# A long convolution by DFT products, split by frequency residues modulo 8, in a fused hybrid layer

## Chip, cores and metric

The kernel runs on one core of a Trainium2 chip. The metric is the time of one execution on the device in microseconds (us), the median of several runs. Times inside an execution are counted from the start of the profiled span.

## The reference

One layer of a hybrid backbone on 128 context tokens and 512 latent tokens, model width 1024, all in float32. The layer has adaLN modulation, a projection, a gated long convolution (Hyena, order 2, 512 channels) beside a retention mixer (4 heads), an output projection, and a mixture of 16384 tiny experts (PEER). The change touches the long convolution alone:

```
def _long_conv(u, k, bias):
    L = u.shape[1]
    uf = jnp.fft.rfft(u.astype(F32), n=2 * L, axis=1)
    kf = jnp.fft.rfft(k, n=2 * L, axis=0)
    y = jnp.fft.irfft(uf * kf[None], n=2 * L, axis=1)[:, :L]
    return (y + u.astype(F32) * bias.astype(F32)).astype(u.dtype)

    z = x1 * _long_conv(v, k[:, 0], fbias[0])
    z = x2 * _long_conv(z, k[:, 1], fbias[1])
```

The filter k of each order comes from a small MLP over positions and an exponential window; it has a forward and a backward half, each of length L. For the latent tokens L is 512, for the context tokens 128.

## The kernel before, in words

The work is written out by hand for each engine, in order, with semaphores. Products go to eight PSUM banks in a ring: each product has a ticket t, `free_bank(pe, t)` waits until the user eight tickets earlier has been read, `filled(eng, t)` waits for the product, `frees` and `readout` mark and await its reading. A program-wide list (`conv_order`) numbers the tickets in the order in which TensorE makes them.

The convolution runs in four stages: context order 1 and 2 (one block of 128 tokens), latent order 1 and 2 (four blocks). Tokens lie on partitions, the 512 channels are the columns. In a latent stage

* `filters(sg, o)`: TensorE makes eight products (four blocks, forward and backward half) of the MLP's hidden state `hid` with `w4`; VectorE multiplies them by the window (L1167, L1168) and writes their sum `he` and difference `ho` (L1174, L1175). The even and the odd filter are enough for the real and imaginary part of its spectrum.
* frequency products: for each of four groups f of 128 frequencies, the cosine matrix times `he` (j = 0), the sine matrix times `ho` (j = 1), both times the input `U[:, b, 0, :]` (j = 2, 3), each a sum over four token blocks; for f = 0 also one row for the last frequency (j = 4). That is 17 products of four matmuls, 68.
* ScalarE copies the filter's spectrum out of the banks with its weight into `Ps`, `Qs`, `Pn` (L788 to L797), two buffers in turn.
* VectorE multiplies the spectra: four products (L1190 to L1193), a difference and a sum into `Rr` and `Ri` (L1196, L1197), and counts `spectrum_ready`.
* when all four groups are there, TensorE makes the four inverse products, each a sum over four groups of `Rr` and of `Ri`: 32 matmuls. VectorE multiplies each by the gate and writes the new `U[:, b, 0, :]` (L1204).

Together 100 matmuls in an order. Each float32 matmul of 128 x 128 by 128 x 512 appears in the trace as two passes (all are issued in `product`, L1496). The filters of the next stage are made by TensorE between a stage's frequency products and its inverse products, and by VectorE ahead of its L1204 steps, in the stage before the one that needs them.

Around it: the matrices (`dftl`) are loaded by GpSimd's queue ahead of the convolution. GpSimd waits for the tenth `spectrum_ready` (the last) and then loads `hyg` and X again; after the last inverse product it loads the modulation rows and the keys. SP's queue loads weight tiles of 2 MB into three slots of `W` in the order of a list; ahead of the convolution it has issued one tile of `peer_wq` (number `W_QP`), and the next waits until the output projection has used its slot. Behind the convolution ScalarE sums squares (L802), VectorE normalises (L1211), and TensorE does the output projection and the expert queries (L1735, the first use of the `peer_wq` tile).

Of the kernel before, what the change touches and what calls it, by code (L numbers as in the profile page):

```python
# [25 lines left out]
ALU = mybir.AluOpType  # L26
# [3 lines left out]
P = 128  # L30
# [29 lines left out]
PI_SAFE = 3.1415925  # L60
FLOAT_LOW = -3.0e38


def shape_constants():
# [5 lines left out]
    for name, L in (("lat", NLAT), ("ctx", P)):  # L70
        t = np.arange(L, dtype=f8)
        ang = 2.0 * np.pi * ((t[:, None] * t[None, :]) % (2 * L)) / (2 * L)
        c, s = np.cos(ang), np.sin(ang)
        s[:, 0] = (-1.0) ** t
        nt = L // P
        out["dft_" + name] = np.concatenate([
            m.reshape(nt, P, L).transpose(1, 0, 2).reshape(P, nt * L) for m in (c, s, s.T)], axis=1)
# [36 lines left out]
def build_trunk_layer(nc, io):  # L114

    ctx = ExitStack()
    with ctx:
# [92 lines left out]
        dftl = seg(DA, 0, 6 * D, "p (m t n) -> p m t n", m=3, t=4)  # L210
        Ps = [seg(TA, 0, 512), seg(TA, 512, 512)]
        Qs = [seg(TA, 1024, 512), seg(TA, 1536, 512)]
# [4 lines left out]
        ho = seg(RA, 9728, 2048, "p (t n) -> p t n", t=4)  # L217
        Rr = seg(HA, 0, 2048, "p (t n) -> p t n", t=4)
# [4 lines left out]
        hyg = seg(TA, 3072, 512)  # L223
# [124 lines left out]
        for n, (sg, o) in enumerate(STAGES):  # L348
            conv_order += [("freq", sg, o, f, j) for f in range(SEGS[sg][1]) for j in range(5 if f == 0 else 4)]
            if n + 1 < len(STAGES):  # L350
                s2, o2 = STAGES[n + 1]
                conv_order += [("filt", s2, o2, t, d) for t in range(SEGS[s2][1]) for d in range(2)]
            conv_order += [("inv", sg, o, t) for t in range(SEGS[sg][1])]
# [8 lines left out]
        def t_inv(s, o, t):  # L362
            return conv_ticket["inv", s, o, t]

# [55 lines left out]
        def readout(eng, t):  # L420
# [8 lines left out]
            yhy_ready x1_ready ss2_ready var2_ready sd2_ready h2_ready keys_loaded topk_done pair_ready exp_done  # L429
# [138 lines left out]
        def _(g):  # L568
# [37 lines left out]
            g.dma_start(dftl, io["dft_lat"].rearrange("p (m t n) -> p m t n", m=3, t=4)).then_inc(s["dft_loaded"], 16)  # L606
# [52 lines left out]
        def _(act):  # L659
# [1232 lines left out]
```

## Time and profile before

| what | value |
|---|---|
| median of 3 runs | 2414.05 us (2413.19 to 2414.65) |
| profiled execution, its own time | 2418.46 us |
| its span, first to last instruction | 2416.5 us |
| mean granted TensorE clock | 0.911 |
| latent convolution in the span | from 441.5 to 632.8 us |

PE is TensorE's matmuls, PEld its weight loads, DVE is VectorE, ACT ScalarE, POOL GpSimd, SP the engine that issues most DMAs. In a row, "out<-in" names the tiles written and read and xN counts instructions. Time is read stage by stage: a busy share over the whole span mixes stages with different limits. The granted clock is a share of full speed; TensorE has two levels, 1.2 and 2.4 GHz.

### The profile page before, as it was taken

To read this page: it belongs to the slowest core of one execution; us is meant where nothing else is said; L and a number is where in the kernel's file an instruction comes from. 1 tells how busy PE (TensorE), PEld (TensorE's weight loads), DVE (VectorE), ACT (ScalarE), POOL (GpSimd) and SP (SyncE) were. 2 spreads that over 40 slices of the span, in tenths; PEclk is the share of its full clock that TensorE was granted. 3 is DMA by queue.
4 is the path that set the end of the run, shared out by engine and by line. 5 is a ranking of instruction groups with operands and counts; after the bars stand their busy time and mean duration, and the time that the engine had idled before them with its cause. 6 is when DMAs were issued, how large, how long until landed. Compare 5 with 4: busy or idle time off the path is not lost.

```text
span 2416.5 us, 19753 instructions
## 1 busy us (share of the span) xinstructions
PE 2098.1 (87%) x6734; PEld 1218.4 (50%) x6734; DVE 1521.1 (63%) x3350; ACT 277.6 (11%) x604; POOL 936.9 (39%) x811
## 2 busy tenths in 40 slices
PE   6999898899887998989755556989999999999996
PEld 2433654343373443434354445656666666666663
DVE  1485623332227999999989995656555665565545
ACT  2101212100111111111111110000000000000000
POOL 1000000000000676777436664545555555555531
PEclk9999998999899899999855557999999999999998
DMA  8145311000441899999689889999999999999983
GB/s 283 61 171 181 132 35 70 0 0 3 152 172 45 316 385 337 346 336 340 228 283 332 322 320 327 403 383 408 409 408 395 408 408 408 408 406 400 402 334 136
DMA packets 192754, 658.04 MB, mean 272 GB/s; under 512 B 16143, under 2 KB 32730, under 8 KB 183120
## 3 DMA queue, kind: packets, MB, share of 16 engines
q0 software_dynamic: 114672, 419.73, 46.5%
q1 hardware_dynamic: 77984, 237.06, 25.7%
q8 instruction: 54, 0.88, 0.1%
q14 instruction: 44, 0.36, 0.0%
HBM read 636.76 MB, written 19.97 MB: 272 GB/s over the span
## 4 chain that ended last, share of the span: by engine, by line
PE 55%; DVE 31%; DMA 10%; issue 2%; ACT 2%; SPq 0%; DVEq 0%; ACTq 0%; PEldq 0%
PE bank L1496 22%; PE bank L1830 15%; PE bank L1844 15%; DMA W<-in_peer_ut 8%; DVE RA L1334 4%; DVE RA L1407 3%; DVE HA L1455 3%; DVE TA L1424 2%; DVE W L1334 2%; DMA W<-in_w_ada 2%; DVE HA L1454 2%; DVE TA L1241 1%; DVE TA L1252 1%; DVE DA L1244 1%; PE bank L1735 1%
## 5 line engine op out<-in xcount | busy, mean ns | idle before, releaser
L653 POOL DMA_INDIRECT RA<-in_peer_u,RA x256 | 379.5, 1483 | 432.3 <-DVE sml L1407 377.2
L1830 PE MATMUL bank<-RA,W 128*128 128x256 f32 x2048 | 460.1, 384 | 36.2 <-DMA W<-in_peer_ut 36.2
L1830 PEld LDWEIGHTS bank<-RA,W 128*128 128x128 f32 x2048 | 392.7, 192 | 121.6 <-issue 36.2
L1844 PE MATMUL bank<-W,HA 128*128 128x512 f32 x1024 | 449.6, 592 | 0.0
L1424 DVE SCALAR_TENSOR_TENSOR TA<-RA,row_gates,TA 128x1024 f32<-128x1024 f32 x254 | 327.1, 1288 | 1.7
L1407 DVE CUSTOM_DVE_ANT_0 RA<-RA,HA 128x1024 f32<-128x1024 f32 x256 | 311.9, 1218 | 0.1
L1844 PEld LDWEIGHTS bank<-W,HA 128*128 128x128 f32 x1024 | 194.6, 190 | 218.5 <-issue 215.2
L653 POOL DMA_INDIRECT RA<-in_peer_v,RA x256 | 249.0, 973 | 118.9 <-issue 77.1
L1818 PE MATMUL bank<-HA 128*128 128x128 f32 x512 | 138.5, 452 | 117.0 <-DVE HA L1455 117.0
L1818 PEld LDWEIGHTS bank<-HA 128*128 128x128 f32 x512 | 119.7, 311 | 135.9 <-DVE HA L1455 126.9
L634 POOL DMA_INDIRECT RA<-in_peer_u,RA x86 | 106.6, 1239 | 199.5 <-DVE RA L1288 116.4
L1496 PE MATMUL bank<-W,HA 128*128 128x512 f32 x320 | 141.5, 603 | 5.2 <-ACT HA L699 5.2
L1496 PE MATMUL bank<-RA,DA 128*128 128x512 f32 (+1 forms) x272 | 120.4, 604 | 8.3 <-DVE RA L1175 7.5
L1783 PE MATMUL bank<-RA,W 128*128 128x512 f32 x240 | 123.1, 609 | 3.9 <-PE bank L1763 3.9
L611 POOL DMA_DIRECT2D TA<-in_hy_norm_g x1 | 0.6, 560 | 310.5 <-DVE HA L1197 310.5
L1496 PE MATMUL bank<-HA,W 128*128 128x128 f32 (+1 forms) x384 | 106.7, 437 | 0.0
L1763 PE MATMUL bank<-DA 128*128 128x512 f32 x176 | 87.4, 629 | 18.8 <-DVEq L1349 10.1
L1334 DVE CUSTOM_DVE_ANT_0 RA<-RA,HA 128x1024 f32<-128x1024 f32 x86 | 102.1, 1223 | 2.6 <-DMA RA<-in_peer_u,RA 1.4
L1496 PEld LDWEIGHTS bank<-W,HA 128*128 128x128 f32 x320 | 61.2, 193 | 83.1 <-issue 77.7
L1468 DVE TENSOR_TENSOR HA<-DA 128x512 f32<-128x512 f32 x21 | 14.6, 694 | 136.2 <-PE bank L1844 112.5
L1468 DVE TENSOR_TENSOR HA<-DA,TA 128x512 f32<-128x512 f32 x22 | 15.2, 693 | 134.4 <-PE bank L1844 134.4
L1763 PE MATMUL bank<-W,DA 128*128 128x512 f32 x168 | 82.1, 617 | 12.5 <-DVEq L1349 7.4
(260 smaller groups left out, 2302.0 us busy)
## 6 DMA issues: line engine op xcount, KB each, us to landing
W<-in_peer_ut SPq DMA_DIRECT2D x64, 1024.0 KB, 12.2
W<-in_peer_v SPq DMA_DIRECT2D x64, 1024.0 KB, 9.0
W<-in_w_ada SPq DMA_DIRECT2D x12, 2048.0 KB, 9.3
W<-in_peer_wq SPq DMA_DIRECT2D x8, 2048.0 KB, 10.4
cells<-W SPq DMA_DIRECT2D x8, 2048.0 KB, 9.5
W<-in_w_in SPq DMA_DIRECT2D x7, 2048.0 KB, 12.6
W<-in_w_out SPq DMA_DIRECT2D x4, 2048.0 KB, 8.4
DA<-cells SPq DMA_DIRECT2D x8, 1024.0 KB, 19.7
```

Source lines behind the costliest of these rows:

```text
L634: g.indirect_dma_start(out=pu[n % PSLOTS], out_offset=None, in_=io["peer_u"], in_offset=bass.IndirectOffsetOnAxis(ap=IDXP[:, n // TOPK, n ...
L653: g.indirect_dma_start(out=rows[n % RSLOTS], out_offset=None, in_=io["peer_u" if what == "dot" else "peer_v"], in_offset=bass.IndirectOffs ...
L1334: V.tensor_tensor_reduce(out=pu[n % PSLOTS], in0=pu[n % PSLOTS], in1=H2[:, 0, :], scale=1.0, scalar=0.0, op0=ALU.mult, op1=ALU.add, accum_ ...
L1407: V.tensor_tensor_reduce(out=urow[n % RSLOTS], in0=urow[n % RSLOTS], in1=H2[:, 1 + n // P, :], scale=1.0, scalar=0.0, op0=ALU.mult, op1=AL ...
L1424: V.scalar_tensor_tensor(acc, v, w, acc, ALU.mult, ALU.add).then_inc(s["vrow_used"], 1)
L1455: V.tensor_scalar(hot2[i], iota[:, :], keyT[1][:, t:t + 1], keyT[2][:, t:t + 1], ALU.is_equal, ALU.mult).then_inc(s["hot_ready"], 1)
L1496: ins = MM(out, l, r, start=(i == 0), stop=(i == len(pairs) - 1))
L1763: ins = MM(ps[:, :], diag[n % DSLOTS], pv[n % PSLOTS][:, j * 512:(j + 1) * 512], start=(k == 0), stop=(k == PSTEP - 1))
L1783: ins = MM(ps[:, :], w[:, k, c], h2T[:, k, 1:NB, :], start=(k == 0), stop=(k == KD - 1))
L1818: MM(bank[4 + g % 4][:, t % 4 * P:(t % 4 + 1) * P], hot2[t % 8], hot1[t % 8], start=True, stop=True).then_inc(s["cell_filled"], 1)
L1830: ins = MM(ps[:, a * ND * P:(a + 1) * ND * P], utile[p % 3][:, a, k, :], h2T[:, k, 1 + NG:NB, :], start=(k == 0), stop=(k == KD - 1))
L1844: ins = MM(bank[2 * b + j][:, :], act_w[p % 2][:, a, b * P:(b + 1) * P], vtile[p % 3][:, a, j * 512:(j + 1) * 512], start=(p == 0 and a == ...
```

## The change

The 512 frequencies of a latent stage are grouped by their residue modulo 8 instead of by 128 in a row. Group 0 holds the multiples of 4 (8r and 8r+4), groups 1, 2 and 3 hold 8r+1, 8r+2 and 8r+3. With the four token blocks x0 to x3 of an operand first folded (sums and differences, with a factor of the root of one half), each group needs two matmuls instead of four in each product. `fold` makes those, in place and into four extra blocks, on VectorE: once for the input, once for `he`, once for `ho`. Forward: 17 products of two matmuls, 34. Inverse: four products for the even frequencies (8 matmuls), which VectorE combines with four sums, and four products for groups 1 and 3 (16 matmuls), to which VectorE adds the even part. 58 matmuls in an order.

The order of work changes too. A latent stage's frequency products are made filter side first (j = 0, 1, 4), then input side (j = 2, 3). VectorE makes the second latent order's filters, and folds them, ahead of the first order's multiplications; they overwrite `he` and `ho`, so VectorE waits for the first order's filter-side products. `Ps` and `Qs` get four buffers each, which lie with the folded input in slot 0 of `W`; the load of the first `peer_wq` tile therefore waits for the last spectrum. The matrices shrink from 6144 to 4608 columns. The context stages compute as before.

```diff
+        Ps = [seg(TA, 0, 512), seg(TA, 512, 512), seg(W, 2048, 512), seg(W, 2560, 512)]
+        Qs = [seg(TA, 1024, 512), seg(TA, 1536, 512), seg(W, 3072, 512), seg(W, 3584, 512)]
+        ut4 = [seg(W, 512 * i, 512) for i in range(4)]
...
+        folds = [([m[:, t, :] for t in range(4)], extra) for m, extra in ((he, het4), (ho, hot4))]
+        folds += [([U[:, 1 + t, 0, :] for t in range(4)], ut4)]
+        def folded(which, g):
+            x, y = folds[which]
+            return ((x[0], y[0]), (x[1], y[2]), (x[2], y[1]), (x[3], y[3]))[g]
...
# sync
+                if n == W_QP:
+                    sp.wait_ge(s["spectrum_ready"], 10)
...
# scalar
+                    if n_freq:
+                        act.wait_ge(s["spectrum_ready"], n_freq)
                     for f in range(nt):
-                        if n_freq >= 2:
-                            act.wait_ge(s["spectrum_ready"], n_freq - 1)
...
# vector, in filters()
+                if sg == 1 and o == 1:
+                    dve.wait_ge(s["z_ready"], 2)
+                    dve.wait_ge(s["u_folded"], 1)
+                    for g in range(4):
+                        filled(dve, t_freq(1, 0, g, 0))
+                        filled(dve, t_freq(1, 0, g, 1))
...
+            E = V
+            def fold(which, done):
+                (x0, x1, x2, x3), (b, d, i1, i3) = folds[which]
+                E.tensor_tensor(b, x1, x3, ALU.add)
+                link(E.tensor_tensor(d, x1, x3, ALU.subtract))
+                E.scalar_tensor_tensor(x1, d, HALF_ROOT, x0, ALU.mult, ALU.add)
+                E.scalar_tensor_tensor(x3, d, -HALF_ROOT, x0, ALU.mult, ALU.add)
+                E.scalar_tensor_tensor(i1, b, HALF_ROOT, x2, ALU.mult, ALU.add)
+                link(E.scalar_tensor_tensor(i3, b, HALF_ROOT, x2, ALU.mult, ALU.subtract))
+                link(E.tensor_tensor(x0, x0, x2, ALU.add))
+                E.scalar_tensor_tensor(x2, x2, -2.0, x0, ALU.mult, ALU.add).then_inc(s[done], 1)
...
+                if sg == 1:
+                    fold(2, "u_folded")
+                    if o == 0:
+                        filters(1, 1)
+                        dve.wait_ge(s["filt_ready"], n_filt)
+                        fold(0, "filt_folded")
+                        fold(1, "filt_folded")
...
-                if n + 1 < len(STAGES):
+                if sg == 0:
                     filters(*STAGES[n + 1])
+                    if o == 1:
+                        dve.wait_ge(s["filt_ready"], n_filt)
+                        fold(0, "filt_folded")
+                        fold(1, "filt_folded")
...
+                dve.wait_ge(s["spectrum_ready"], n_freq)
+                ev, od, second, turned = (filled(dve, t_even(o, i)) for i in range(4))
+                V.tensor_copy(tt4[0], second[:, :])
+                link(V.tensor_copy(tt4[1], turned[:, :]))
+                dve.sem_inc(bank_freed[t_even(o, 2) % 8], 1)
+                dve.sem_inc(bank_freed[t_even(o, 3) % 8], 1)
+                V.tensor_tensor(tt4[2], ev[:, :], tt4[0], ALU.subtract)
+                V.tensor_tensor(tt4[3], od[:, :], tt4[1], ALU.subtract)
+                link(V.tensor_tensor(tt4[0], ev[:, :], tt4[0], ALU.add))
+                link(V.tensor_tensor(tt4[1], od[:, :], tt4[1], ALU.add))
...
+                    ti = t_inv(1, o, t)
+                    frees(V.tensor_tensor(tt4[t], filled(dve, ti)[:, :], tt4[t], ALU.add), ti)
+                    readout(dve, ti)
+                    V.tensor_tensor(U[:, b0 + t, 0, :], tt4[t], U[:, b0 + t, 1 + o, :], ALU.mult).then_inc(s["z_ready"], 1)
...
# tensor
+            for o in range(2):
+                pe.wait_ge(s["filt_folded"], 2 * o + 2)
+                for g in range(4):
+                    for j in (0, 1, 4) if g == 0 else (0, 1):
+                        forward(o, g, j)
+                if o == 0:
+                    filters(1, 1)
+                pe.wait_ge(s["u_folded"], o + 1)
+                for g in range(4):
+                    forward(o, g, 2)
+                    forward(o, g, 3)
+                pe.wait_ge(s["spectrum_ready"], 6 + 4 * o)
+                even = [[(EVEN, Rr, 0), (EVEN + 1, Ri, 0)], [(EVEN + 2, Rr, 0), (EVEN + 3, Ri, 0)],
+                        [(SECOND, Rr, 2), (SECOND + 1, Ri, 2)], [(SECOND, Ri, 2), (SECOND + 2, Rr, 2)]]
+                for i in range(4):
+                    product(free_bank(pe, t_even(o, i))[:, :], t_even(o, i), [(dftl[:, m, :], y[:, g, :]) for m, y, g in even[i]])
+                for t in range(4):
+                    m = ODD + 4 * t
+                    product(free_bank(pe, t_inv(1, o, t))[:, :], t_inv(1, o, t),
+                            [(dftl[:, m, :], Rr[:, 1, :]), (dftl[:, m + 1, :], Ri[:, 1, :]),
+                             (dftl[:, m + 2, :], Rr[:, 3, :]), (dftl[:, m + 3, :], Ri[:, 3, :])])
```

## Rows read from the trace of the kernel before

**Rows 1.** The page's first line.

```profile
span 2416.5 us, 19753 instructions
```

**Rows 2.** Chain that ended last, the latent convolution: start us, us, what.

```profile
440.88 0.61 DVE RA L1175
...
441.53 96.25 PE bank L1496 x216
537.78 0.83 issue
538.61 58.91 PE bank L1496 x136
...
601.51 30.57 PE bank L1496 x64
...
632.11 0.70 DVE RA L1204
```

**Rows 3.** Waits from 385 to 700: total us, times, longest.

```profile
DVE TA L1190 <- PE bank L1496: 58.6, 6, 9.9
...
DVE RA L1204 <- PE bank L1496: 45.6, 7, 10.1
```

**Rows 4.** Timeline of TensorE, several stretches: start us, us, instructions, idle before.

```profile
403.83 7.33 PE L1496 MATMUL bank<-RA,X 128*128 128x512 f32 x10 [3.43 <-DVE RA L1175]
...
441.53 61.53 PE L1496 MATMUL bank<-RA,DA 128*128 128x512 f32 x136 [7.47 <-DVE RA L1175]
...
510.05 27.73 PE L1496 MATMUL bank<-HA,DA 128*128 128x512 f32 x64
538.61 58.89 PE L1496 MATMUL bank<-RA,DA 128*128 128x512 f32 x136 [0.83 <-issue]
601.51 30.56 PE L1496 MATMUL bank<-HA,DA 128*128 128x512 f32 x64 [4.00 <-DVE HA L1197]
...
665.73 8.79 PE L1735 MATMUL bank<-RA,W 128*128 128x128 f32 x64 [0.98 <-ACT RA L663]
...
1241.09 2.16 PE L1818 MATMUL bank<-HA 128*128 128x128 f32 x8 [0.80 <-DVE HA L1455]
```

**Rows 5.** Stretches: length, busy us by engine (PE, PEld, DVE, ACT, POOL), clock, DMA.

```profile
441.00:478.00 37.00, 36.47 (x78) 14.85 (x79) 7.13 (x12) 3.84 (x6) 0.00 (x0) 0.92 0.00 0
...
538.00:598.00 60.00, 58.89 (x136) 24.74 (x136) 12.20 (x20) 6.23 (x10) 0.00 (x0) 1.00 0.00 0
...
1300.00:1400.00 100.00, 51.82 (x193) 44.76 (x193) 99.97 (x266) 14.19 (x25) 64.55 (x48) 0.50 0.87 315
```

**Rows 6.** Timeline of VectorE, the filters of the first latent order.

```profile
429.74 0.69 DVE L1167 TENSOR_TENSOR TA<-bank,X 128x512 f32<-128x512 f32 x1
430.35 0.68 DVE L1168 TENSOR_TENSOR TA<-bank,X 128x512 f32<-128x512 f32 x1
...
440.79 0.69 DVE L1175 TENSOR_TENSOR RA<-TA 128x512 f32<-128x512 f32 x1
```

**Rows 7.** Timeline of VectorE, first and last of one group's six multiplications.

```profile
570.18 0.69 DVE L1190 TENSOR_TENSOR TA<-bank,TA 128x512 f32<-128x512 f32 x1 [9.44 <-PE bank L1496]
...
573.31 0.68 DVE L1197 TENSOR_TENSOR HA<-TA 128x512 f32<-128x512 f32 x1
```

**Rows 8.** Timeline of VectorE, three linked steps of the filter MLP's sine.

```profile
117.38 2.12 DVE L1020 SCALAR_TENSOR_TENSOR TA<-TA 64x512 f32<-64x512 f32 x3
```

**Rows 9.** Groups by line and shape, whole span: busy us, mean ns, idle before.

```profile
L789 ACT ACTIVATE TA<-bank 128x512 f32<-128x512 f32 x6 | 3.6, 597 | 45.3 <-PE bank L1496 45.3
...
L1211 DVE SCALAR_TENSOR_TENSOR RA<-RA,sml,TA 128x512 f32<-128x512 f32 x5 | 3.4, 750 | 0.0
```

**Rows 10.** DMA issues from 380 to 700: KB each, median us to landing.

```profile
W<-in_peer_wq SPq DMA_DIRECT2D x5, 2048.0 KB, 8.0
...
X<-in_x_sample POOLq DMA_DIRECT2D x1, 2048.0 KB, 10.2
```

**Rows 11.** Timeline of SP's DMA issues from 590 to 700.

```profile
656.94 18.07 SPq L511 DMA_DIRECT2D W<-in_peer_wq  x3
```

More of the change, by code:

```diff
@@ L60 @@
 PI_SAFE = 3.1415925
+HALF_ROOT = math.sqrt(0.5)
 FLOAT_LOW = -3.0e38
@@ L68, in shape_constants, with waves @@
     out["ident"] = np.eye(P)
-    for name, L in (("lat", NLAT), ("ctx", P)):
-        t = np.arange(L, dtype=f8)
-        ang = 2.0 * np.pi * ((t[:, None] * t[None, :]) % (2 * L)) / (2 * L)
-        c, s = np.cos(ang), np.sin(ang)
[L74 to L77, printed above, removed]
+    t = np.arange(P, dtype=f8)
+    ang = 2.0 * np.pi * ((t[:, None] * t[None, :]) % (2 * P)) / (2 * P)
+    c, s = np.cos(ang), np.sin(ang)
+    s[:, 0] = (-1.0) ** t
+    out["dft_ctx"] = np.concatenate([c, s, s.T], axis=1)
+    r = np.arange(P, dtype=f8)
+    freqs = [np.concatenate([8 * r[:P // 2], 8 * r[:P // 2] + 4])] + [8 * r + c for c in (1, 2, 3)]
+    half = np.where(r < P // 2, 1.0, -1.0)
+    def waves(k, t):
+        ang = 2.0 * np.pi * ((k[:, None] * t[None, :]) % (2 * NLAT)) / (2 * NLAT)
+        c, s = np.cos(ang), np.sin(ang)
+        s[k == 0] = (-1.0) ** t
+        return c, s
+    blocks = []
+    c, s = waves(freqs[0], r)
+    blocks += [c.T, c.T * half, s.T, s.T * half]
+    for g in (1, 2, 3):
+        c, s = waves(freqs[g], r)
+        blocks += [c.T, s.T, -s.T]
+    c, s = waves(freqs[0], r)
+    blocks += [c, s, c * half[:, None], s * half[:, None]]
+    c, s = waves(freqs[2], r)
+    blocks += [c, s, -s]
+    for q in range(4):
+        for g in (1, 3):
+            blocks += list(waves(freqs[g], P * q + r))
+    out["dft_lat"] = np.concatenate(blocks, axis=1)
     feats, wins = [], []
@@ L222, in build_trunk_layer @@
         junk2 = seg(TA, 2048, D)
-        hyg = seg(TA, 3072, 512)
+        hyg = seg(TA, 5120, 512)
         gy = [seg(TA, 3584, 512), seg(TA, 4096, 512)]
@@ L363, in t_inv, with t_even @@
             return conv_ticket["inv", s, o, t]
+        def t_even(o, i):
+            return conv_ticket["even", 1, o, i]
         T_OUT = T_CONVL + len(conv_order)
@@ L605, in _ @@
             g.wait_ge(s["yret_ready"], NB)
[L606 removed]
+            g.dma_start(dftl, io["dft_lat"].rearrange("p (m n) -> p m n", m=36)).then_inc(s["dft_loaded"], 16)
             g.wait_ge(s["states_stored"], 32)
@@ new lines, in _ @@
+            for o in range(2):
+                pe.wait_ge(s["filt_ready"], o + 1)
+                if o:
+                    pe.wait_ge(s["z_ready"], 1)
+                for j in range(5):
+                    tk = t_freq(0, o, 0, j)
+                    ps = free_bank(pe, tk)
+                    if j == 4:
+                        product(ps[0:1, :], tk, [(dftc[:, 1, 0, 0:1], he[:, 0, :])])
+                    else:
+                        product(ps[:, :], tk, [(dftc[:, j % 2, 0, :], (he[:, 0, :], ho[:, 0, :], U[:, 0, 0, :], U[:, 0, 0, :])[j])])
+                filters(*STAGES[o + 1])
+                pe.wait_ge(s["spectrum_ready"], o + 1)
+                product(free_bank(pe, t_inv(0, o, 0))[:, :], t_inv(0, o, 0), [(dftc[:, 0, 0, :], Rr[:, 0, :]), (dftc[:, 2, 0, :], Ri[:, 0, :])])
@@ new lines, in forward @@
+            def forward(o, g, j):
+                tk = t_freq(1, o, g, j)
+                if j == 4:
+                    product(free_bank(pe, tk)[0:1, :], tk, [(dftl[:, m, 0:1], x) for m, x in zip(FWD0["sin"], folded(0, 0))])
+                    return
+                mats = (FWD0 if g == 0 else FWD[g])["sin" if j % 2 else "cos"]
+                product(free_bank(pe, tk)[:, :], tk, [(dftl[:, m, :], x) for m, x in zip(mats, folded(min(j, 2), g))])
+            for o in range(2):
+                pe.wait_ge(s["filt_folded"], 2 * o + 2)
[18 more added lines that the diff above has]
+                             (dftl[:, m + 2, :], Rr[:, 3, :]), (dftl[:, m + 3, :], Ri[:, 3, :])])
```

79 lines of the change are left out of this document (30 added, 49 removed).

## Prediction

> **What bounds the kernel now.** I read the page first, for the span of 2416.5 us [rows 1]. Its shares are means over stages with different limits, so I went to the chain of waits in order of time for the latent convolution. The reader is to see that from 441.53 to 632.81 the chain is almost one engine: 216, 136 and 64 TensorE passes, with a few microseconds of VectorE between them [rows 2]. Each product in the code is two passes, so 136 passes are the 68 forward products of an order and 64 are its 32 inverse products: the "100 products". VectorE takes part in the waits as the one that waits: 58.6 us ahead of its spectrum multiplications and 45.6 us ahead of its last step, each time for TensorE [rows 3]. So the passes set the time of this stage, and what VectorE does there is mostly covered. The stage runs from 441.49 (end of the last filter step) to 632.80, so 191.3 us.
>
> The timeline of TensorE gives the prices [rows 4]: 136 passes take 58.89 us when the engine was warm, 0.433 us a pass. The same 136 take 61.53 us after an idle gap of 7.47 us, and 64 passes take 30.56 us after 4.0 us of waiting against 27.73 us without. So a restart after a gap costs 2.6 to 2.8 us; by the stretches, the clock is then at its lower level for a while and at the full one again well before the batch ends [rows 5]. A handover from TensorE to VectorE costs little: the 64 passes end at 632.07 and VectorE starts at 632.11, and the batch's last pass adds about 0.16 us above its pitch; I use 0.2 us.
>
> VectorE's prices come from its timeline. Unlinked 512-column steps follow each other every 0.60 us and end 0.69 us after they start; a filter set of four blocks lasts from 429.74 to 441.48, so 11.7 us [rows 6]. One frequency group's six multiplications last from 570.18 to 573.99, so 3.85 us with the wait to the next [rows 7].
>
> **The change part by part.** It removes 42 products an order, 84 passes, 168 in all: 72.7 us at 0.433. That isn't the gain, since the folds and a new order of VectorE's work stand where TensorE ran without a break.
>
> *The fold.* Eight steps on VectorE, three of them linked (the next waits for their end). Five of the eight are scalar_tensor_tensor with constants. The nearest row is three linked ones with constants at 512 columns: 2.12 us, 0.72 a step after taking off the tail [rows 8]; so one lasts about as long as a tensor_tensor. So a fold is 5 x 0.60 + 3 x 0.72 = 5.16 us. Bounds: 8 x 0.60 = 4.8 if links cost nothing; 8 x 0.79 = 6.3 if each step costs the 0.75 of the form with a per-partition scalar [rows 9] and waits for the one before. I take 5.16, as the nearest row has constants too. The linked steps are dearer here by 0.12 us. The Trainium skill (VectorE: DVE Perf Modes, The DRAIN you can't avoid) says that a semaphore between two steps costs nothing extra; by that four folds on the path would be 1.4 us shorter in sum and the time 2372.6; the row decides.
>
> *The path through the two orders*, from VectorE's end of the filters at 441.49:
>
> 1. Folds of the first even and odd filters; TensorE waits for both: 2 x 5.16 plus 0.2 for the wait ahead and the tail = 10.5.
> 2. TensorE, 9 filter-side products (36 passes): 15.6, and a restart after a long gap, 2.7 = 18.3. VectorE meanwhile does the context block's product and folds the input (0.7 + 5.2), covered by about 12 us.
> 3. Now VectorE builds the *second* order's filters, ahead of its spectrum work, and it may start only when TensorE has read the first ones: two passes of the first filter product and a handover, 1.1, the filter set 11.7, the second product 0.2 late = 13.0.
> 4. Folds of those filters: 10.5. Beside 3 and 4, TensorE does 16 filter passes and the 32 input passes, 20.8, and is ready 2.9 us before VectorE; with that cover gone TensorE's end would count.
> 5. Four groups of multiplications, 4 x 3.85 = 15.4. TensorE idles some 18 us, as it needs all four groups.
> 6. Even part (16 passes) and inverse (32): 20.8 + restart 2.8 = 23.6. VectorE's two copies out of the banks (0.69 each, as other steps that read a bank [rows 7]) and four sums, 3.9 us, lie under the 32 passes.
> 7. Second order, 36 filter-side passes: 15.6, no gap, as its folds are long done. Under it VectorE ends the first order (0.2 + 1.4) and folds the new input (5.2), 8.8 us before it's needed; without that cover up to 5.2 would show.
> 8. Two input products for the first group (8 passes), handover: 3.7.
> 9. Four groups at 3.85, while TensorE delivers one each 3.46: 15.4. TensorE then idles about 5.3 us, between the two gaps priced above, so a restart is due.
> 10. Even and inverse: 23.6, handover 0.2.
> 11. Sum and product of the last block: 0.69 + 0.04 + 0.68 = 1.4.
>
> Sum: 10.5 + 18.3 + 13.0 + 10.5 + 15.4 + 23.6 + 15.6 + 3.7 + 15.4 + 23.8 + 1.4 = 151.2. Against 191.3 that's 40.1 us less.
>
> *What I cost at nothing.* ScalarE's evacuations into four buffers instead of two: 0.6 us each [rows 9] against 1.73 us a product. The smaller matrix load: 36 blocks of 128 columns instead of 12 of 512 and long ahead of use. The 2 MB load of the first peer_wq tile, moved behind the last spectrum because its slot holds buffers now: it's issued at about 567.5 instead of ahead of the stage, takes about 8.0 us, and beside the 2 MB of X (10.2 us alone) at worst the sum of the two, so it lands by 590 [rows 10]. Its use starts at 665.73 today [rows 4], 625.6 then: 35 us of cover. What stands behind it in SP's queue is held until 656.94 today [rows 11], as it waits for the output projection; GpSimd's queue gets no wait. Behind the stage the same chain starts with ScalarE's squares of the last result and moves up as a whole.
>
> **Bounds.** Folds: -1.4 to +4.6 us. Three restarts: a gap of 0.83 us cost nothing [rows 2], so down to -8.3; the dearest row is ten passes in 7.33 us, 3.0 extra [rows 4], so +0.7. Handovers and group pitch: 1 us each way. The gain is 33.8 to 50.8 us.
>
> **Rivals.**
> *A: TensorE stays the bound.* If all folding hid under passes, 248 passes x 0.433 + 2.7 + 1.4 = 111.5 us would be left, a gain of 79.8, 2334 us. For it: VectorE is busy only 12.2 of 60 us there now [rows 5]. Against: passes wait for both folds, and all four groups for step 4. Chance 0.04.
> *B, the other side: the clock doesn't come back.* TensorE now works in batches with gaps. Later in the kernel, where it runs bursts of about 2.2 us with 0.8 us of waiting, the granted clock is 0.50 throughout, the lower of its two levels, 1.2 GHz [rows 4, 5]. With every pass at that lower level, 0.866 us, TensorE sets steps 3 to 5 (48 passes and the last group, 45.7) and 8 to 9 (32 passes and the last group, 31.8) as well, and the sum is 10.5 + 31.2 + 45.7 + 41.6 + 31.2 + 31.8 + 41.8 + 1.4 = 235.2 us: 43.9 slower, 2458.0. It decides from the point where half of the loss (40.1 of 84.0 us) comes in. Against: batches here are 15 to 36 us long, and each that started cold today was back at the full level [rows 4, 5]. The Trainium skill (TensorE: Matmul & The Clock Gate, A second HAM failure mode: psum-queue depth-cycling) warns of just this, a clock that falls back between groups of products that cycle through the banks. Chance 0.04.
> *C: VectorE's new steps cost more than their upper bound*, so that steps 1, 3, 4, 5 and 9 (64.8 us) grow by over a tenth: a gain of 5 to 33 us, 2395 in the middle. VectorE's step lasts 0.69 beside a busy TensorE [rows 7] and an idle one [rows 6] alike, which speaks against it. Chance 0.06.
> *D: nothing measurable changes*, were the stage off the path; the chain says otherwise. Chance 0.01.
>
> **How the numbers follow.** The forecast has 0.85. The profiled execution took 2418.46 us, 4.4 above the median of the runs; taking 40.1 off it gives 2378.4, and off the median 2414.05, 2374.0. Its bounds, 33.8 to 50.8, are 2363 to 2380 us; I add the 1.5 us by which the runs of before differ above: 2363 to 2382. About 0.2% (5 us) is what a measurement of this kernel can tell from no change. Faster: forecast, A and C, 0.95; same 0.01; slower, B, 0.04.
>
> **What would show it.** In the profile after, the stage should last 151 us, with TensorE idle about 18 us twice (10 us of it behind the first folds, on top of today's 7.5; then ahead of the first even products) and about 5 us once. A fold should last 5.2 us. VectorE should sit idle about 12 us ahead of the second filter set, and TensorE's passes should be 248. I'm wrong if a fold is well off 5.2, if the restarts last longer than six or so slow passes, or if the chain behind 632.8 doesn't simply move up.

## The result, and the profile after

| | before | after |
|---|---|---|
| median | 2413.62 us (2413.15 to 2414.65, 4 runs) | 2384.11 us (2382.12 to 2387.16, 4 runs) |
| profiled execution, its own time | 2418.46 us | 2387.16 us |

The ratio is 0.9878, with a 95% interval of 0.9861 to 0.9895: shorter by 29.5 us (1.2%) in the medians, 31.3 between the two profiled executions. The prediction gave 2374.0 us, 40.1 us less, and a range of 2363 to 2382. The time lies 2.1 us above the range: the direction and the length of the stage were right, but a quarter of the gain is missing, nearly all of it outside the stage.

The page's first line [rows 1]:

```profile
span 2385.3 us, 19492 instructions
```

The line numbers move: L1175 is now L1226, L1190 to L1197 are L1260 to L1267, L1496 is L1588, L1735 is L1844; the fold is L1232 to L1239; the new last steps are L1295 (sum) and L1297 (product) for L1204. Timeline of TensorE after, in the convolutions and in the output projection behind them (start us, us, instructions, idle before) [rows 4]:

```profile
452.13 2.07 PE L1588 MATMUL bank<-RA,DA 128*128 128x512 f32 x2 [17.98 <-DVE RA L1239]
...
509.92 23.41 PE L1588 MATMUL bank<-HA,DA 128*128 128x512 f32 x48 [18.37 <-DVE HA L1267]
533.16 1.02 PE L1588 MATMUL bank<-RA,DA 128*128 128x512 f32 x2
...
568.51 23.13 PE L1588 MATMUL bank<-HA,DA 128*128 128x512 f32 x48 [5.71 <-DVE HA L1267]
598.50 1.97 PE L1596 MATMUL bank<-ident,RA 128*128 128x128 f32 x8 [6.86 <-DVE RA L1303]
601.19 16.97 PE L1588 MATMUL bank<-W,TA 128*128 128x512 f32 x32 [0.72 <-issue]
...
626.95 9.37 PE L1844 MATMUL bank<-RA,W 128*128 128x128 f32 x64 [0.98 <-ACT RA L711]
...
683.36 16.84 PE L1588 MATMUL bank<-W,TA 128*128 128x512 f32 x32 [3.32 <-ACT TA L711]
...
705.37 15.67 PE L1588 MATMUL bank<-W,TA 128*128 128x512 f32 x32 [3.42 <-ACT TA L711]
...
727.76 16.83 PE L1588 MATMUL bank<-W,TA 128*128 128x512 f32 x32 [4.97 <-ACT TA L711]
...
754.59 8.50 PE L1588 MATMUL bank<-RA,W 128*128 128x512 f32 x16 [0.98 <-ACT RA L711]
```

The rows up to 568.51 are what the prediction asked for: TensorE idles 18 us twice and 5.7 us once, each time for VectorE, where in before it was VectorE that waited [rows 3]. (7.4 us of the first gap lie ahead of the stage's start, as in before.) The timeline of VectorE in the same stage [rows 6, 7]:

```profile
441.60 0.69 DVE L1232 TENSOR_TENSOR DA<-RA 128x512 f32<-128x512 f32 x1
442.21 0.69 DVE L1233 TENSOR_TENSOR DA<-RA 128x512 f32<-128x512 f32 x1
442.93 0.69 DVE L1234 SCALAR_TENSOR_TENSOR RA<-DA,RA 128x512 f32<-128x512 f32 x1
...
446.80 0.69 DVE L1232 TENSOR_TENSOR HA<-RA 128x512 f32<-128x512 f32 x1
...
471.74 0.69 DVE L1218 TENSOR_TENSOR TA<-bank,X 128x512 f32<-128x512 f32 x1 [13.64 <-PE bank L1588]
...
483.68 0.69 DVE L1232 TENSOR_TENSOR DA<-RA 128x512 f32<-128x512 f32 x1
...
494.06 0.68 DVE L1260 TENSOR_TENSOR TA<-bank,TA 128x512 f32<-128x512 f32 x1
...
498.05 0.69 DVE L1260 TENSOR_TENSOR TA<-bank,TA 128x512 f32<-128x512 f32 x1 [0.19 <-issue]
...
552.63 0.69 DVE L1260 TENSOR_TENSOR TA<-bank,TA 128x512 f32<-128x512 f32 x1 [12.54 <-PE bank L1588]
...
591.67 0.69 DVE L1295 TENSOR_TENSOR TA<-bank,TA 128x512 f32<-128x512 f32 x1 [2.02 <-PE bank L1588]
592.40 0.69 DVE L1297 TENSOR_TENSOR RA<-TA,RA 128x512 f32<-128x512 f32 x1
```

Each border of a step can be read there: the folds of the first filters start at 441.60 and 446.80 (5.20 us each), the second filters at 471.74, their folds at 483.68, the groups at 494.06 and 552.63. The stage ends at 593.09 and lasts 151.5 us from 441.57, where the last filter step ends; 151.2 was predicted, and before it was 191.3.

So 39.7 us are won where the stage ends (632.80 against 593.09). At the first pass of the latent queries, the L1496/L1588 batch of 16 behind the output projection, 34.65 are left (789.24 in before, 754.59 in after). The rows above show where 5 us went: in the same order, with the same passes and the same gaps directly ahead of them, four batches of 32 passes take 16.97, 16.84, 15.67 and 16.83 us, where in before they take 15.88, 13.97, 15.50 and 16.33; the 64 passes at 626.95 take 9.37 instead of 8.79 [rows 4]. Timeline of TensorE before, the same batches, with the first transposition of the stretch ahead of them:

```profile
638.25 1.97 PE L1504 MATMUL bank<-ident,RA 128*128 128x128 f32 x8 [6.18 <-DVE RA L1211]
640.94 15.88 PE L1496 MATMUL bank<-W,TA 128*128 128x512 f32 x32 [0.72 <-issue]
...
721.55 13.97 PE L1496 MATMUL bank<-W,TA 128*128 128x512 f32 x32 [3.32 <-ACT TA L663]
740.69 15.50 PE L1496 MATMUL bank<-W,TA 128*128 128x512 f32 x32 [3.42 <-ACT TA L663]
762.90 16.33 PE L1496 MATMUL bank<-W,TA 128*128 128x512 f32 x32 [4.97 <-ACT TA L663]
789.24 9.95 PE L1496 MATMUL bank<-RA,W 128*128 128x512 f32 x16 [0.98 <-ACT RA L663]
```

The granted clock differs with them. The batch behind the 3.32 us gap runs at the full level throughout in before (columns as in [rows 5]):

```profile
721.00:735.00 14.00, 13.45 (x32) 6.07 (x33) 9.73 (x26) 0.45 (x1) 0.00 (x0) 1.00 0.00 0
```

In after it starts at the lower one, 0.50, and has 0.82 as a whole:

```profile
683.00:687.00 4.00, 3.64 (x5) 1.61 (x6) 3.90 (x6) 0.26 (x1) 0.00 (x0) 0.50 0.02 4
683.00:700.00 17.00, 16.64 (x32) 7.22 (x33) 9.54 (x26) 0.26 (x1) 0.00 (x0) 0.82 0.01 1
```

Stretches of before from the end of the convolutions to the latent queries, and of the dense stage at the kernel's end:

```profile
633.00:789.00 156.00, 124.36 (x544) 79.05 (x544) 73.05 (x229) 30.13 (x61) 8.12 (x11) 0.90 0.38 129
...
1481.00:2395.00 914.00, 891.37 (x3072) 587.24 (x3072) 520.67 (x671) 42.09 (x77) 475.67 (x390) 0.99 0.98 386
```

and the same of after:

```profile
593.00:755.00 162.00, 129.87 (x545) 81.41 (x546) 73.39 (x231) 30.27 (x61) 8.02 (x11) 0.88 0.37 126
...
1447.00:2363.00 916.00, 892.73 (x3071) 588.09 (x3072) 520.69 (x671) 42.09 (x77) 475.94 (x390) 0.99 0.98 385
```

TensorE is busy 129.87 us instead of 124.36 with one pass more in the window; VectorE and ScalarE do the same in the same time; the mean granted clock is 0.88 instead of 0.90. TensorE's 5.5 us more are that pass and the loss of 5.1. What follows, from the first pass of the latent queries to the first of the dense stage, takes as long in both (692.1 and 692.2 us). Another 3.3 us are lost in the dense stage, from 1446.8 to 2363.4 in after, 916.6 us, and from 1481.3 to 2394.6 in before, 913.3; its DMA share is 0.98 in both. So of the 10.6 us that are missing against the forecast, 0.4 lie in the stage, 5.1 in the projection behind it and 3.3 in the dense stage; the other 1.8 are that the profiled execution of before stood 4.8 us above its kernel's median and that of after 3.1.

### The profile page after: what moved, and what is told of

It reads as the page before. It is cut to its first block, busy times and chain, and to the rows that moved or that the text cites. A ratio compares the mean times of both kernels' runs of the same rounds, so it can differ in the third digit from the quotient of the medians.

```text
span 2385.3 us, 19492 instructions
## 1 busy us (share of the span) xinstructions
PE 2032.9 (85%) x6566; PEld 1190.3 (50%) x6566; DVE 1565.3 (66%) x3418; ACT 277.4 (12%) x604; POOL 937.1 (39%) x811
## 4 chain that ended last, share of the span: by engine, by line
PE 37%; DVE 28%; DMA 9%; issue 2%; ACT 1%; SPq 0%; DVEq 0%; ACTq 0%; PEldq 0%
PE bank L1939 16%; PE bank L1953 15%; DMA W<-in_peer_ut 8%; PE bank L1588 4%; DVE RA L1426 4%; DVE RA L1499 3%; DVE HA L1547 3%; DVE TA L1516 2%; DVE W L1426 2%; DVE HA L1546 2%; DVE TA L1333 1%; DVE TA L1344 1%; DVE DA L1336 1%; PE bank L1844 1%; DVE TA L1341 1%
## 5 line engine op out<-in xcount | busy, mean ns | idle before, releaser
L1588 PE MATMUL bank<-W,HA 128*128 128x512 f32 x320 | 141.2, 602 | 5.3 <-ACT HA L747 5.3
L1560 DVE TENSOR_TENSOR HA<-DA 128x512 f32<-128x512 f32 x21 | 14.6, 694 | 140.4 <-PE bank L1953 116.3
L1588 PE MATMUL bank<-HA,W 128*128 128x128 f32 (+1 forms) x384 | 106.6, 436 | 0.0
L1588 PEld LDWEIGHTS bank<-W,HA 128*128 128x128 f32 x320 | 61.2, 193 | 82.9 <-issue 77.5
L1588 PE MATMUL bank<-W,TA 128*128 128x512 f32 x160 | 80.3, 666 | 13.3 <-ACT TA L711 12.5
```

The costliest lines, as they stand in the source:

```text
L1588: ins = MM(out, l, r, start=(i == 0), stop=(i == len(pairs) - 1))
```

## The experiments

Two theories stood at first. Theory 1: the 5 us are the granted clock, which falls and rises at other batches when the work is shifted. Theory 2: the 2 MB load that the change moved behind the last spectrum comes late. Later runs ask what the clock costs in either kernel, and which steps of the stage are on its path. All times of a kernel are medians; ratios are to the kernel before on the same chip (its medians there: 2416.41 for the first four, 2418.1 for the next four, 2415.18 for the last three; its single runs lay between 2411.5 and 2422.6).

**Three more squares behind the convolutions, e1_delay_after** (after; ScalarE repeats the first block's square, 2.2 us, which only shifts what follows):

```diff
...
             act.wait_ge(s["z_ready"], 10)
-            for b in range(NB):
+            for b in (0,) * 3 + tuple(range(NB)):
...
```

> The changed kernel, with ScalarE squaring the first block three times more behind the convolution (0.74 us each, 2.2 us in all, off nothing else); the result is the same. Theory 1 (the loss behind the stage is TensorE's clock: its level falls and comes back at moments that do not move with the work, so which batches run at the lower level changes with every shift): the stretch from the first transposition behind the convolution to the first pass of the latent queries, 156.1 us in the changed kernel against 151.0 before, goes back to about 151, and the total falls by about 3 us in spite of the added 2.2, to 2381. Theory 2 (the moved 2 MB load and the loads of X land later against the work behind): the stretch stays at 156 or gets a little shorter as the loads have 2.2 us more, and the total rises by up to 2.2, to 2386.

**Two more squares in the kernel before, e2_delay_before** (the same edit with 2, 1.5 us):

> The kernel before, with ScalarE squaring the first block twice more behind the convolution (0.74 us each, 1.5 us in all); nothing of the change is in it, the result is the same. Theory 1 (clock levels change at moments that do not move with the work): shifted by 1.5 us the batches behind stand against those moments about as in the changed kernel, so the stretch from the first transposition to the latent queries grows from 151.0 to some 155 or 156 us, and the total by 5 to 7 us, to 2419 to 2421. Theory 2 (loads moved by the change land late): nothing of it is here; the stretch stays at 151.0 and the total rises by 1.5, to 2415.

Stretch from the end of the convolutions to the latent queries, of after with the three squares:

```profile
592.00:750.00 158.00, 124.19 (x544) 78.94 (x544) 72.74 (x229) 32.38 (x67) 7.34 (x10) 0.90 0.37 127
```

and of before with the two:

```profile
638.00:801.00 163.00, 129.29 (x544) 81.03 (x544) 73.30 (x230) 31.72 (x65) 8.51 (x11) 0.87 0.36 124
```

They change places: TensorE is busy 124.19 us in the changed kernel and 129.29 in the kernel before. From the first transposition to the first pass of the latent queries it is 150.8 us (599.59 to 750.42) and 156.0 (645.05 to 801.07), where the unshifted kernels have 156.1 and 151.0. The changed kernel with the squares took 2381.5 us (ratio 0.9853, 0.9834 to 0.9871; without them 0.9878 and, in e7_after_again, 0.9863), so 2.2 us more work cost nothing; the kernel before with them took 2422.31 (ratio 1.0024, 1.0012 to 1.0035), so 1.5 us more work cost 5.9 in the medians. The late load is no explanation: the kernel before doesn't have it there and takes 156 us, the changed kernel keeps it and takes 151. Theory 2 has fallen.

**Without the folds of the second latent filters, e3_no_second_folds** (after):

```diff
...
                         dve.wait_ge(s["filt_ready"], n_filt)
-                        fold(0, "filt_folded")
-                        fold(1, "filt_folded")
+                        dve.sem_inc(s["filt_folded"], 1)
+                        dve.sem_inc(s["filt_folded"], 1)
...
```

> The changed kernel without the two folds of the second latent order's filters, so its second order is computed from unfolded filters. Theory 1 (folds of the filters lie on the path at 5.2 us each, as predicted): the convolution ends 10.4 us earlier than in the changed kernel (at 582.7 instead of 593.1), VectorE going from the last filter step straight to the multiplications, TensorE's input passes being done by then for each group. Rival (TensorE's passes cover most of them): it ends less than 3 us earlier. The total follows by 10 us or 3 us, with a few us either way for what the clock does behind.

Measured: 2371.7 us (0.9817, 0.9797 to 0.9836). The stage lasts 141.0 us instead of 151.5: 10.5 us, what the two folds cost (step 4). Timeline of VectorE, last filter step and first multiplication:

```profile
483.12 0.69 DVE L1226 TENSOR_TENSOR RA<-TA 128x512 f32<-128x512 f32 x1
484.32 0.69 DVE L1260 TENSOR_TENSOR TA<-bank,TA 128x512 f32<-128x512 f32 x1 [0.51 <-DVE RA L1226]
```

**Second filters behind the first order's multiplications, e4_late_filters** (after; on TensorE they move behind the input products):

```diff
...
-                    if o == 0:
-                        filters(1, 1)
-                        dve.wait_ge(s["filt_ready"], n_filt)
-                        fold(0, "filt_folded")
-                        fold(1, "filt_folded")
                 for f in range(nt):
...
+                if o == 0:
+                    filters(1, 1)
+                    dve.wait_ge(s["filt_ready"], n_filt)
+                    fold(0, "filt_folded")
+                    fold(1, "filt_folded")
                 dve.wait_ge(s["spectrum_ready"], n_freq)
                 ev, od, second, turned = (filled(dve, t_even(o, i)) for i in range(4))
...
```

> The changed kernel with the second latent order's filters and their folds moved behind the first order's multiplications, on VectorE, and TensorE's products for them behind its input products; the result is the same. Theory 1 (VectorE's filter set and folds, 13.0 + 10.5 us, stand on the path ahead of the first multiplications, and would lie beside the even and inverse passes instead): TensorE's idle gap of 18 us ahead of the even products goes to under 3 us with no restart, the order begins its second round at 512 instead of 533, the convolution ends at about 573 instead of 593.1, the total is 2364 give or take 5 for the clock behind. Rival (VectorE is full there too: even part, inverse steps and the input's fold come after the folds and hold the second order up): the end is moved by less than 8 us.

Measured: 2370.69 us (0.9804, 0.9785 to 0.9824); the stage lasts 137.9 us (439.91 to 577.80), 13.6 less, between the two theories, and the whole is 1.7 us above what theory 1 allowed. Timeline of TensorE:

```profile
489.67 21.08 PE L1588 MATMUL bank<-HA,DA 128*128 128x512 f32 x48
515.21 2.04 PE L1588 MATMUL bank<-RA,DA 128*128 128x512 f32 x2 [4.46 <-DVEq L1291]
```

The gap of 18.37 us and the restart ahead of the 48 passes are gone (21.08 instead of 23.41). But a new wait stands behind: the second order's products need the banks of the even products, and VectorE reads these only behind the two folds (4.46 us, and a restart).

**TensorE kept busy in the convolutions' gaps, e5_warm_conv** (after; extra products of the identity into a free bank):

```diff
...
+            def keep_busy(t, n, rhs):
+                ps = free_bank(pe, t)
+                for _ in range(n):
+                    MM(ps[:, :], ident[:, :], rhs, start=True, stop=True)
             for o in range(2):
+                if o == 0:
+                    keep_busy(t_freq(1, 0, 0, 0), 20, U[:, 1, 1, :])
                 pe.wait_ge(s["filt_folded"], 2 * o + 2)
...
+                keep_busy(t_even(o, 0), (12, 6)[o], U[:, 1, 1, :])
                 pe.wait_ge(s["spectrum_ready"], 6 + 4 * o)
...
```

> The changed kernel with TensorE kept busy in three idle stretches of the convolutions: 20 extra 128 x 512 products (0.87 us each, into a bank that is free, results unused) ahead of the filters' products, 12 ahead of the first order's even products and 6 ahead of the second order's. Theory 1 (a block that TensorE begins after an idle stretch pays 2.6 to 2.8 us of slower passes, because the granted clock has dropped meanwhile): the 36 passes and the two blocks of 48 run at 0.43 to 0.44 us a pass from their first, so 48 passes take about 21 us instead of 23.1 to 23.4 and 36 take about 15.6 instead of 18.4; the end of the convolutions moves from 593.1 to about 585.5. What the time behind it gains or loses depends on how its batches then fall (0 to 5 us), so 2376 to 2381 in all. Rival (the first passes of a block are slow for their own sake, by their wait or their operands): 48 passes still take 23 us, and the stage ends at 593 or later by what the extra products overrun.

Measured: 2373.31 us (0.9818, 0.9794 to 0.9842), 10.3 under the unaltered kernel on the same chip and 2.7 under what I expected, as the projection stretch became 2.7 us shorter too. Timeline of TensorE:

```profile
505.61 20.87 PE L1588 MATMUL bank<-HA,DA 128*128 128x512 f32 x48 [1.66 <-DVE HA L1267]
...
561.66 20.87 PE L1588 MATMUL bank<-HA,DA 128*128 128x512 f32 x48 [0.56 <-DVE HA L1267]
```

The stretch around the first of these batches, and the first 4 us of the same batch in the unaltered kernel:

```profile
505.00:526.00 21.00, 20.39 (x48) 9.15 (x49) 8.57 (x13) 0.00 (x0) 0.00 (x0) 1.00 0.00 0
```

```profile
509.00:513.00 4.00, 3.08 (x4) 1.51 (x5) 0.87 (x2) 0.00 (x0) 0.00 (x0) 0.50 0.00 0
```

48 passes take 20.87 us, 0.435 a pass, at a granted clock of 1.00 from the start, where it was 0.50: the restart is the clock, and the rival (first passes slow for their own sake) has fallen. The stage lasts 144.3 us (439.69 to 583.98), 6.9 less than in e7_after_again, for three restarts, 2.3 each; I had put them at 2.6 to 2.8.

**TensorE kept busy in the projection stretch alone, e6_warm_proj** (after; the same helper, ahead of the waits for the activations):

```diff
...
             def out_block(b, w_first):
+                if b == 0:
+                    busy(t_yT(0, 0), 7, yret[:, 1, :])
                 pe.wait_ge(s["yhy_ready"], b + 1)
...
+                if b >= 2:
+                    busy(t_y(b, 0), (7, 0, 4, 4, 5)[b], yret[:, b, :])
                 readout(pe, t_yT(b, 0))
...
```

and 4 ahead of the first `h2_turn`.

> The changed kernel with extra 128 x 512 products on TensorE in the projection stretch alone: 4 ahead of the transpositions of the convolved rows, 7 ahead of those of the latent rows, 4, 4 and 5 ahead of the output blocks 3 to 5. The convolutions aren't touched. Theory 1 (the 5 us that the changed kernel loses there are the same passes at a lower granted clock, because TensorE idled ahead of them): the 32-pass blocks all take about 14.0 us where they took 15.7 to 17.0, and the stretch from the first transposition to the first pass of the latent queries takes 149 to 152 us instead of 156; the whole 2379 to 2382. Rival (the 5 us come from something that isn't TensorE's clock, a transfer or VectorE's copies): the stretch stays at 156 or more, and the whole at 2384 or above.

Measured: 2369.04 us (0.9809, 0.9781 to 0.9837), 14.6 under the unaltered kernel. Timeline of TensorE:

```profile
672.47 3.60 PE L1804 MATMUL bank<-RA,ident 128*128 128x512 f32 x8
675.95 13.97 PE L1588 MATMUL bank<-W,TA 128*128 128x512 f32 x32
...
739.78 8.62 PE L1588 MATMUL bank<-RA,W 128*128 128x512 f32 x16 [1.01 <-ACT RA L711]
```

Every batch of 32 takes 13.97 us, and 597.61 to 739.78 is 142.2 us. I had expected 149 to 152, and 2379 to 2382 for the whole: I had counted three late batches, but the first batch of the stretch (16.97) and the first 64 passes of the prompt's queries (9.37, now 7.38) were slow as well.

**The changed kernel once more, e7_after_again:**

> The changed kernel once more, unaltered, beside the other three on one chip. Theory 1: its convolutions end 39 to 40 us earlier than before on any chip; the projection stretch has two lengths (151 or 156 us from the first transposition to the first pass of the latent queries) according to where its batches fall against the steps of the granted clock; a ratio of 0.986 to 0.989. Rival (the difference in the projection stretch belongs to the change itself): 156 us in every profile of it.

Measured: 2383.6 us (0.9863, 0.9839 to 0.9886); the stage lasts 151.2 us, the stretch 156.1 (596.41 to 752.50). Both profiles of the unaltered kernel agree in this, as the rival had it, and batch by batch to 0.02 us (16.95, 16.84, 15.67 and 16.83); that the change itself isn't the cause rests on the two shifted kernels. "Two lengths" was too simple: the stretch has 156.0 us in e3_no_second_folds, 156.2 in e4_late_filters, but 153.4 in e5_warm_conv and 153.8 in e8_by_part. Nor are the steps of the clock tied to moments of the execution, as theory 1 had it in e1_delay_after: the stretch starts at 598.50, 596.41, 588.34 and 583.20 us in the four profiles of the changed kernel and its variants with 156. What those four share is what TensorE did just before: a last batch of 48 passes in 22.99 to 23.19 us, then 6.9 us without a pass. That gap is one thing that decides, as of what lies ahead of the stretch the squares lengthen it alone: from 6.86 to 9.11 us (156.1 to 150.8) and, in the kernel before, from 6.18 to 7.56 (151.0 to 156.0). The other two have the gap of 6.9 us and another last batch (20.87 and 23.70 us); that the batch decides too is not shown, and why a longer gap can shorten what follows stays open.

**Cut by part of the spectrum, e8_by_part** (the late filters, and TensorE starts the even filters' products behind the first fold alone; the second of the two later folds goes behind the even sums):

```diff
...
-                pe.wait_ge(s["filt_folded"], 2 * o + 2)
+                pe.wait_ge(s["filt_folded"], 2 * o + 1)
                 for g in range(4):
-                    for j in (0, 1, 4) if g == 0 else (0, 1):
-                        forward(o, g, j)
+                    forward(o, g, 0)
+                forward(o, 0, 4)
+                pe.wait_ge(s["filt_folded"], 2 * o + 2)
+                for g in range(4):
+                    forward(o, g, 1)
...
```

> The second latent filters' chain behind the first order's multiplications, as in e4_late_filters, and TensorE's products cut by part of the spectrum: those of part 0 start behind the first fold, those of part 1 behind the second, and the even sums stand between the two folds of the second order. Theory 1 (the folds cost what they take only where TensorE waits for both): TensorE's first pass comes 5.2 us earlier than in e4, its second order starts without the gap of 4.46 us and the restart behind it, and the convolutions take about 12 us less than in e4, 566 instead of 577.8 at their end; the whole 2355 to 2363. Rival (the second part is late anyway, the blocks of four products end in a new wait for the second fold or for a bank): at most 5 us less than e4, 2366 or above.

Measured: 2356.13 us (0.9751, 0.9728 to 0.9774). Timeline of TensorE:

```profile
443.26 2.07 PE L1589 MATMUL bank<-RA,DA 128*128 128x512 f32 x2 [12.79 <-DVE RA L1239]
...
483.06 21.08 PE L1589 MATMUL bank<-HA,DA 128*128 128x512 f32 x48
503.98 1.02 PE L1589 MATMUL bank<-RA,DA 128*128 128x512 f32 x2
```

TensorE idles 5.2 us less ahead of its first pass, and its first gap behind that is the one ahead of the second order's even products (5.70 us); the stage lasts 126.6 us (437.89 to 564.46), 11.3 less than with the late filters alone.

**The kernel before with TensorE kept busy in the projection stretch, e9_before_warm, and after the same, e10_after_warm:**

> The kernel before, with the extra products of e6_warm_proj in the same places of the projection stretch (6 instead of 7 ahead of the first transposition) and 6 more ahead of the last transposition, so that TensorE doesn't idle there. Theory 1 (the stretch behind the convolutions takes what the granted clock makes of it, in either kernel): from the end of the convolutions to the first pass of the latent queries 147 us instead of 156.4, as in e6; the whole 7 to 12 us under the kernel before. Rival (the loss belongs to the change alone, so the kernel before has nothing to win there): the stretch stays within 2 us of 156.4, and the whole within 3 us of the kernel before.

> The changed kernel with the extra products of e6_warm_proj and 6 more ahead of the last transposition of the stretch, the counterpart of e9_before_warm. Theory 1: with the clock held in both kernels, the stretch takes the same time in both to within 1 us, so what the convolutions give (39 to 40 us) reaches the first pass of the latent queries whole; the whole of it is 37 to 42 us under e9_before_warm, the rest being the scatter of the last stage. Rival (something else behind the convolutions is slower in the changed kernel): 35 us or less under e9_before_warm at the first pass of the latent queries.

Measured: 2407.31 us (0.996, 0.9948 to 0.9973) and 2370.23 (0.9814, 0.9795 to 0.9833). The stretch of before with the extra products:

```profile
634.00:780.00 146.00, 138.06 (x600) 82.73 (x598) 72.16 (x227) 29.51 (x61) 6.95 (x10) 1.00 0.40 137
```

and of after with them:

```profile
593.00:739.00 146.00, 137.93 (x599) 82.66 (x598) 72.28 (x229) 29.29 (x59) 6.20 (x8) 1.00 0.40 137
```

The clock is 1.00 in both, and the end of the convolutions to the first pass of the latent queries is 146.8 us in both (633.49 to 780.31, 592.23 to 739.03); before loses 9.6 us there, after 14.7. With that the convolutions' gain arrives whole (41.3 at the latent queries, 1.9 of it because this profile of before began its latent convolution later), and 37.1 us are left between the medians, at the low end of what I had expected; 3.2 of the rest go in the dense stage, 911.7 against 914.9 us.

**All of it together, e11_best** (by part, with the extra products in the projection and in the two gaps left in the convolutions):

> e8_by_part with the extra products of e10_after_warm in the projection stretch and in the two gaps that are left in its convolutions (14 ahead of the first part's products, 6 ahead of the second order's even products). Theory 1: the two restarts go (2.5 us each), so the convolutions end at about 558.5 instead of 564.5, and the projection stretch loses another 11 to 12 us; the whole 2336 to 2345. Rival (the extra products come in the way of the real ones): 2350 or above.

Measured: 2345.35 us (2335.93 to 2347.29; 0.9694, 0.9667 to 0.9721), 0.35 above the expected range. Timeline of TensorE, the second order's last block and the batch of the latent queries:

```profile
544.83 20.87 PE L1589 MATMUL bank<-HA,DA 128*128 128x512 f32 x48 [0.55 <-DVE HA L1262]
...
713.89 7.10 PE L1589 MATMUL bank<-RA,W 128*128 128x512 f32 x16 [1.06 <-ACT RA L711]
```

The stage lasts 120.7 us (446.49 to 567.15), 5.9 less than by part; that it ends at 567 and not at 558.5 is because this execution reached the stage 8.6 us later. It is the fastest version here, 38 us under the changed kernel, which was measured on another chip; by the ratios (0.9694 against 0.9863 and 0.9878) it is 41 to 44.

## Why the prediction was wrong, step by step

**The stage was right.** The steps against the borders in the trace after (11 steps, grouped where the trace shows one border):

| step | predicted us | measured us |
|---|---|---|
| 1 folds | 10.5 | 10.56 (441.57 to 452.13) |
| 2, and the first 1.1 of 3 | 19.4 | 19.61 (to 471.74) |
| 3, second filters | 11.9 | 11.94 (to 483.68) |
| 4 folds | 10.5 | 10.38 (to 494.06) |
| 5 four groups | 15.4 | 15.86 (to 509.92) |
| 6 even and inverse | 23.6 | 23.24 (to 533.16) |
| 7, 8 second order's products | 19.3 | 19.47 (to 552.63) |
| 9 four groups | 15.4 | 15.88 (to 568.51) |
| 10 even and inverse | 23.8 | 23.16 (to 591.67) |
| 11 last sum and product | 1.4 | 1.42 (to 593.09) |
| sum | 151.2 | 151.5 |

The other signs came as well: 248 passes, and a fold of 5.20 us; VectorE sat idle 13.6 us ahead of the second filters, where 12 was written. The groups were mis-sized a little: 4.00 us apart instead of 3.85, as 0.19 us without a visible releaser stand between two of them. Steps 6 and 10 were put 0.4 and 0.6 us too high, as a restart costs 2.3 to 2.5 us (23.13 and 23.41 us against 20.87) and not 2.8. That the two errors cancel, and the sum fits to 0.3 us, is luck. TensorE was ready 2.5 us ahead of VectorE in step 4; the prediction wrote 2.9, but its own terms, 13.0 + 10.5 - 20.8, give 2.7. A linked step costs about 0.12 us more than an unlinked one (442.21 to 442.93 against 441.60 to 442.21), as taken; the removed folds gave back 10.5 us, so these links are paid for on the path. The Trainium skill's rule (VectorE: DVE Perf Modes, The DRAIN you can't avoid), that a semaphore between steps costs nothing extra, doesn't hold for these: the measured 0.12 us a link decides.

**The step that failed** is "Behind the stage the same chain starts with ScalarE's squares of the last result and moves up as a whole." It starts so, and within the projection it keeps its order, its waits and its gaps, but not its length: 156.1 us instead of 151.0. Behind a gap of 3 to 5 us there the clock had fallen in one kernel and not in the other. The batch behind the 3.32 us gap ran at a granted clock of 1.00 in before; in after it started at 0.50 and took 2.87 us more (16.84 against 13.97). The two shifted kernels show it both ways, and with TensorE kept busy (e9_before_warm, e10_after_warm) the difference is gone. So the cause of these 5 us is shown; why of two equal gaps one lets the clock fall and the other does not stays open (e7_after_again). I had priced restarts inside the stage and taken the stretch behind as a constant; its own rows (15.88, 13.97, 15.50 and 16.33 us for the same 32 passes) said that it needn't be one. The Trainium skill (TensorE: Matmul & The Clock Gate, HAM oscillation — how this bites in real kernels) describes the pattern, batches that start cold because the wait ahead of them, there for a transfer, lets the clock fall; the trace agrees, with 13.97 us warm and up to 16.97 cold.

**The range** held only the stage's unknowns, so any loss behind it fell out. With 5 us for the stretch in it the upper end would have been 2387; without the 5.1 us the measured median would have been 2379.0, inside the range as it stood.

**What stays open** is the dense stage. The three profiles of before and its variants have 913.3, 911.3 and 911.7 us there, the ten of the changed kernel and its variants 911.0 to 919.9, 915.8 in the mean. It moves its weights at a DMA share of 0.98, and slices with less transfer fall at other places in each profile. Whether the 3.3 us are this scatter or belong to the change was not settled.

**Rivals.** A (TensorE stays the bound) didn't happen: it idles 35 us in the stage. B as priced, a clock at the lower level throughout the stage, didn't happen either: each batch came back to 0.43 us a pass. A clock that falls between batches did strike in small, in the projection. C asked for steps dearer by a tenth: the folds came as taken, the groups 4% above. D: the stage is on the path. The load moved behind the last spectrum did no harm: it was issued at 568.55, no tile of `peer_wq` took more than 19.8 us to land, and its first use is at 626.95.

## What to carry to other kernels

A change inside one stage also changes what TensorE does just ahead of the next, and a stretch of TensorE batches with gaps of a few microseconds between them needn't keep its length: price it from its own rows, with all batches warm (at the full level from their first pass) and all cold as its two ends, and put the difference into the range. Where TensorE idles such a few microseconds ahead of a batch on the path, extra products into a free bank that end before the wait does are worth trying: they gave 14 us here in the changed kernel and 8 in the kernel before. And when two engines take turns, move work that isn't needed yet behind what the other engine waits for (the late filters, 13.6 us of the stage), start the waiting engine on the first part that is ready, and look whose banks it needs next (by part, another 11.3).

## What the runs showed of the hardware that was not expected

Added work can make a kernel faster: products that nobody uses took 14.6 us off the changed kernel and 7.9 off the kernel before. And a delay isn't worth its own length: 2.2 us of squares that nobody uses cost the changed kernel nothing, 1.5 us of them cost the kernel before 5.9. One program on one chip had runs 10 us apart (the kernel before, 2411.53 to 2421.76 us), so differences of a few us were read here from stretches of the profiles, not from single times.
